# Numerator copies ahead of the next scaled state, and a second numerator bank in the first pass, in a hybrid mLSTM / HGRN2 layer

### Which function is being tuned?

```
s = einsum('bhtk,bhsk->bhts', q, k) * D
num = einsum('bhts,bhsv->bhtv', s, v) + g * einsum('bhtk,bhkv->bhtv', q, C)
den = sum(s, -1) + g * einsum('bhtk,bhk->bht', q, n)
h = num / max(abs(den), exp(-m_t))
C_new = decay * C + einsum('bhs,bhsk,bhsv->bhkv', w, k, v)
hm = layernorm(h, m_ln)
hm = (hm * sigmoid(o) + m_skip * silu(conv(x))) * silu(z)
```

### Which lines change?

In `mlstm` of the ScalarE program, `num_copy` is called ahead of `m_state`. In pass 0 the numerators take banks 4 and 5 by turns, where they had bank 4 alone; in pass 1, where bank 5 holds the samples' numerator, they keep bank 4.

```diff
@@ tensor_program, m_out
-                b = hbank(ringN, ("n", p, h, i), a_out, p, h, i)
+                b = hbank(ringN[p], ("n", p, h, i), a_out, p, h, i)
@@ scalar_program, num_copy
-                b = 5 if i == 8 else ringN.of("n", p, h, i)
+                b = 5 if i == 8 else ringN[p].of("n", p, h, i)
@@ scalar_program, mlstm
                 for A in range(37):
                     h, i = divmod(A, 8)
                     h2, i2 = divmod(A - 1, 8)
-                    if A < 32:
-                        m_state(p, h, i)
                     if 0 < A < 33:
                         num_copy(p, h2, i2)
                         if p == 1 and i == 0:
                             num_copy(p, h2, 8)
+                    if A < 32:
+                        m_state(p, h, i)
                     if A > 0 and h2 < 3:
                         tok(p, h2 + 1, i2)
@@ rings
-        ringN, ringS, ringC = Ring("N", [4], table), Ring("S", [5], table), Ring("C", [6], table)
+        ringN = [Ring("N0", [4, 5], table), Ring("N1", [4], table)]
+        ringS, ringC = Ring("S", [5], table), Ring("C", [6], table)
```

### What does the profiler show before the change?

How to read it: one execution, slowest core, us unless ns; L and a number is a source line. 1 busy time by engine, 2 the same in 40 slices (tenths; PEclk the granted TensorE clock), 3 DMA queues, 4 the chain that set the end, 5 groups by cost and what they waited for, 6 DMA issues and landing times.

```text
span 1295.9 us, 22311 instructions; the slowest of 8 cores (1280.4 to 1295.9 us)
## 1 busy us (share of the span) xinstructions
PE 966.9 (75%) x5354; PEld 508.2 (39%) x5354; DVE 689.0 (53%) x1610; ACT 534.0 (41%) x1134; POOL 374.2 (29%) x458
## 2 busy tenths in 40 slices
PE   3989878875788763887987778877646767777397
PEld 2446434432344321443454444544433433334143
DVE  4333555552455653462356676666425576777425
ACT  3554555553453330343554555555324322232023
POOL 4121323222114443100123333333231354454400
PEclk9997999996797876898988898988767887897599
DMA  9261221221413233922513433334324434222273
GB/s 208 74 114 17 36 46 35 33 34 17 65 34 50 34 50 87 275 99 65 98 27 91 96 90 64 78 79 98 84 64 91 100 97 119 70 82 70 90 176 146
DMA packets 78807, 106.36 MB, mean 82 GB/s; under 512 B 4731, under 2 KB 63739, under 8 KB 78558
## 3 DMA queue, kind: packets, MB, share of 16 engines
q0 software_dynamic: 16960, 39.85, 19.3%
q1 hardware_dynamic: 61726, 65.08, 15.8%
HBM read 117.78 MB, written 26.98 MB: 112 GB/s over the span
## 4 chain that ended last, share of the span: by engine, by line
PE 46%; DVE 19%; issue 16%; ACT 10%; POOL 4%; DMA 3%; DVEq 2%; POOLq 1%; ACTq 1%; SPq 0%
PE bank L610 19%; PE bank L786 7%; PE bank L656 5%; DVE s_AC L1519 3%; PE bank L705 2%; PE bank L642 2%; DMA s_xtO<-x 2%; DVE s_t1t L1402 1%; PE bank L450 1%; DVE s_SG L1572 1%; DVE s_CF L1349 1%; POOL s_SQ L1824 1%; DVE s_st L1365 1%; PE bank L492 1%; DVE s_t1t L1407 1%
## 5 line engine op out<-in xcount | busy, mean ns | idle before, releaser
L610 PE MATMUL bank<-s_xnT,s_wr 128*128 128x384 bf16 (+1 forms) x1920 | 446.1, 387 | 90.6 <-ACT s_QS L970 26.8
L610 PEld LDWEIGHTS bank<-s_xnT,s_wr 128*128 128x128 bf16 x1920 | 192.5, 106 | 280.6 <-issue 170.9
L1047 ACT ACTIVATE s_Stt<-s_SG,s_Rt 128x128 f32<-128x128 f32 x120 | 48.1, 401 | 207.0 <-DVE s_SG L1572 187.8
L1824 POOL TENSOR_TENSOR s_SQ<-s_Oh 128x384 bf16<-128x384 f32 (+1 forms) x40 | 38.2, 955 | 199.3 <-ACT s_Oh L1059 179.4
L1777 POOL DMA_DIRECT2D s_wr<-w_seq x60 | 35.5, 591 | 202.0 <-PE bank L610 125.1
L1572 DVE SCALAR_TENSOR_TENSOR s_SG<-s_SG,s_Rt,bank 128x128 f32<-128x128 f32 x128 | 43.9, 343 | 76.2 <-PE bank L709 43.8
L905 ACT ACTIVATE s_Cd<-s_CF,s_DECb 128x257 bf16<-128x257 f32 x60 | 30.7, 512 | 113.7 <-DVE s_CF L1349 113.7
L1519 DVE TENSOR_TENSOR_SCAN s_AC<-s_msk,s_A 128x384 f32<-128x384 bf16 (+1 forms) x40 | 42.4, 1059 | 44.8 <-ACT s_A L988 44.7
L705 PE MATMUL bank<-s_Stt,s_QMf 128*128 128x128 f32 x240 | 58.6, 329 | 10.1 <-ACT s_Stt L1047 9.9
L1815 POOL TENSOR_TENSOR s_QMf<-s_QS,s_A 128x512 f32<-128x512 bf16 (+2 forms) x40 | 45.4, 1143 | 67.9 <-ACT s_Rt L1001 54.4
L1928 POOL TENSOR_TENSOR s_XA<-s_t1t,s_zb 128x768 bf16<-128x768 f32 (+1 forms) x20 | 36.6, 1829 | 97.8 <-DVE s_t1t L1407 62.9
(11 more groups left out here) (261 smaller groups left out, 2018.4 us busy)
## 6 DMA issues: line engine op xcount, KB each, us to landing
s_wr<-w_seq POOLq DMA_DIRECT2D x60, 512.0 KB, 5.6
s_Y<-x SPq DMA_DIRECT2D x17, 512.0 KB, 14.0
y<-s_Y SPq DMA_DIRECT2D x17, 512.0 KB, 2.7
s_Sst<-sS SPq DMA_DIRECT2D x16, 512.0 KB, 5.0
sSo<-s_Sst SPq DMA_DIRECT2D x16, 512.0 KB, 4.1
s_Cst<-sC SPq DMA_DIRECT2D x16, 512.0 KB, 4.0
sCo<-s_Cst SPq DMA_DIRECT2D x16, 512.0 KB, 3.0
s_xtO<-x SPq DMA_DIRECT2D x9, 512.0 KB, 11.8
```

The costliest lines, as they stand in the source:

```text
L610: m = e.matmul(banks[b][:, 0:n], lhsT=wr[:, slot, k, :], rhs=xnT[:, k, c0:c0 + n], start=k == 0, stop=k == 7)
L1047: e.activation(func=AF.Copy, out=Stt[i % 2][:], in_=SG[:, h, :], scale=Rt[h % 2][:, i:i + 1]).then_inc(*a_tile.up(p, h, i, "St"))
L1824: e.tensor_tensor(out=SQ[:, 0:t1 - t0, :], in0=Oh[:, o:o + t1 - t0, :], in1=Oh[:, o:o + t1 - t0, :], op=ALU.mult).then_inc(*g_post.up(p, h ...
```

### What were the times without the change?

| what | value |
|---|---|
| median of 3 runs | 1298.72 us (1294.74 to 1341.01) |
| profiled execution | 1297.39 us |
| span of its slowest core (core 7) | 1295.9 us |
| spans of the eight cores | 1280.4 to 1295.9 us |
| busy share of that span: TensorE, weight loads, VectorE, ScalarE, POOL | 75%, 39%, 53%, 41%, 29% |
| mean granted TensorE clock of the cores | 0.863 to 0.876 |
| chain that ended last, by engine | TensorE 46%, VectorE 19%, nothing visible 16%, ScalarE 10%, POOL 4%, DMA 3% |

### Faster or slower?

Run time went down by 3.0%.

The changed kernel takes 1257.28 us (median of 4 runs, 1256.26 to 1262.05) against 1297.76 us of the kernel before in the same session (median of 4): ratio 0.9703, 95% interval 0.9666 to 0.9739. So 38 to 42 us were gained; 31.5 were forecast, as 1267 with the range 1256 to 1282; the time lies 1.3 us above the lower edge. In some executions of either kernel the cores of a die run some per cent longer at a lower granted clock; the ratios leave these executions out.

What follows compares the result with a forecast made beforehand. VectorE's statistics wait some 0.9 us nearly every step for ScalarE's numerator copy, queued behind `Cd`, and hand the wait on to TensorE. First-pass waits 9.2, second-pass waits 17.3 and clock 5.0 sum to 31.5 us: median 1267, range 1256 to 1282.

Steps and rivals of the forecast that it cites:

- One sign of being wrong: ScalarE, both loops: the prediction would be wrong if a numerator copy was seen waiting with `Cd` behind it.
- The second numerator bank adds nothing: First-pass tail: with the copy early, even one bank would be free before its next matmul; no gain from the second.
- First pass, the waits: Head changes 2.7 us, mid-head stalls with gating 2.3, first stall (step 4) 0.6, tail 3.6: 9.2 us gained.
- First pass, the clock: Dense groups behind three of five long stalls keep TensorE's upper clock, 1.67 us each: 5.0 us, bounds 0 and 8.4.
- Second pass, the waits that pass whole: In 15 of 31 intervals between `CF` updates VectorE's 0.91 us wait is on the path: 13.6 us.
- I count nothing: Second pass, TensorE's clock: waits ahead of dense work shrink less than in the first pass, so no gain was counted.
- Second pass, the 16 other intervals: Of 31 intervals between `CF` updates, nothing passes in 8; in 8 others the middle was taken, 3.7 us.
- TensorE stays the bound: Rival: first-pass stalls give nothing, clock stays low; only the tail and second pass gain, 20.9 us, 1278; chance 0.27.
- More comes back: Rival: all five first-pass stalls keep the upper clock (8.4), eight middle second-pass intervals pass whole (7.3): 1260; chance 0.10.
- The copies are not early: Rival: a gate copy in ScalarE's in-order queue holds the numerator; only 0.26 us in perhaps 20 steps remains: 1293; chance 0.08.
- VectorE meets POOL: Rival: VectorE's L1385 and L1445 fall under POOL operations in both passes, costing up to 30.6 us: 1303; chance 0.05.
- my main case: Whole kernel: a gain of 26 to 36 us, with the predicted time of 1267; chance 0.50.

Runs made afterwards that it cites:

- e1: Changed kernel with one numerator bank in both passes, so the new ScalarE order alone: 1256.68 us, ratio 0.9677 to the kernel before.
- e2: Changed kernel with `m_state` called ahead of `num_copy` again, so the two banks alone: 1296.18 us, ratio 0.9999 to the kernel before.
- e6: Kernel before, with eight useless TensorE matmuls inside each of the five long first-pass stalls: 1290.80 us, ratio 0.9948.
- e9: Changed kernel submitted again unchanged, for a second profiled execution: 1257.34 us, ratio 0.9678 to the kernel before.
- e8: Kernel before, with a few useless TensorE matmuls in short second-pass waits ahead of the three low-clock intervals: 1292.41 us, ratio 0.9958.

### Why was the prediction right, and where its sizes were off?

- **What bounds, and the mechanism**: borne out. The statistics' wait for the numerator is gone (1.0 us, forecast under 8), and by e1 and e2 it is the order that does it. One sign of being wrong did show: in the second loop numerator copies wait some 19 us in all with a `Cd` behind them (longest 2.3, and 2.6 of it for POOL's `hn`). It costs little: `Cd` still starts within 0.15 us of its update's end in 28 of 31 steps, as before, and at the other three, the head changes, it comes 0.8 to 1.1 us later behind the gate copy, but those intervals are as long as before on the mean of the eight cores (22.8 us together). "The second numerator bank adds nothing" is e1.
- **First pass, the waits**: forecast 9.2. Counted from the update of `CF` before the gating step, the dense matmuls of the head changes come 0.93, 1.00 and 1.01 us earlier (0.91 forecast), those of the mid-head stalls 1.32 and 1.27 (1.17), the step-4 stall gave 0.9 (0.6) and the tail, the last seven intervals, 4.1 (3.6): 10.5. Most of the difference is the overlap of 0.08 that each wait had also taken; some of the tail's may be the clock, as its first interval lost 0.6 in e6 without the order.
- **First pass, the clock**: forecast 5.0 (three stalls of five). The rest of the loop's 15.7 is 5.2; in the profile two groups ran at the upper level, two began there and fell midway, and one was low. On the eight cores the clock stayed up in 14 of the 24 intervals of head changes and in 1 of the 16 of mid-head stalls, in none of the 40 before: the three I counted are the right kind, but not all of them. Which of them is not settled by the wait's length alone (e9). The price of one, 1.67, is e6's.
- **Second pass, the waits that pass whole**: 15 x 0.91 = 13.6 was forecast; 16 passed, 15.7 us.
- **Second pass, "I count nothing" for the clock**: the step that failed. I looked only at the wait right ahead of dense work, and took the row with 2.18 us and a full clock as a sign that shorter waits cost nothing. Three intervals had the low clock among several short waits. They gave 7.3 us (6.0 on the mean of the eight cores); the one with the 1.50 us at 1090.95 I had even named as one in which nothing passes. They looked bound by TensorE's dense groups, and were, at half the clock. e8 shows 5.1 us of it (3.9 on the mean) without the order.
- **Second pass, the 16 other intervals**: 3.7 forecast. Without those three, and the one that passed whole, 12 are left, and they lost 3.5 us, or 0.4 on the mean of the eight cores, where I had a gain. Two of them were held up 3.1 us by the gating's wait under POOL; the others differ as much between cores of one kernel. The two errors have opposite signs and cancel in part, which is luck: 19.5 against 17.3, or 21.1 on the mean.
- **The rivals.** "TensorE stays the bound" is out: the stalls gave 5.5 us and the clock nearly as much. "More comes back" had the time nearly right, 1260, but not the cause: the first pass's clock gave 5, not 8.4, and the middle intervals lost. "The copies are not early" is out by the timelines. "VectorE meets POOL" happened on a line that I had not named, L1407, and for 3.1 us in place of 30.6; L1385 (853 ns before, 854 after) and L1445 (684, 715) hardly moved.
- **The number.** The medians gained 40.5, the first pair of traces 35.3: that trace was of the longest run. The second one, with 40.2, bears out the medians. So the gain lies outside of my main case (26 to 36), and the range held by 1.3 us only.

### What carries over to other kernels?

In a queue that runs in order, put first the copy whose input is ready first: a copy behind a wait holds everything behind it on its engine and the engines that wait for it. When two copies on two engines end the same stalls a few tenths apart, move both; each alone shows little. And read the granted clock over the whole stretch in which TensorE works with short gaps, not only behind its longest wait, and on more than one core.

### What did the runs show of the hardware?

- A wait on VectorE costs its idle time and the overlap of 0.08 us with the instruction ahead of it: 0.91 idle, 1.00 lost.
- The lower clock came among four waits of 1.07, 0.57, 0.45 and 0.76 us on one core, before the last two of them, and did not come with 1.22, 0.57, 1.04 and 1.07 us on another; and it followed on one wait of 2.53 us but not on another of the same length (3.62 and 1.89 us for eight matmuls).
- Eight useless matmuls, 1.89 us, inside a stall kept the upper level for the work behind it at the three head changes on all eight cores, at the two mid-head stalls on three of eight (e6).
- A pair of VectorE's gating instructions takes 1.15 us alone, and took 2.79 and 2.59 under POOL's scaled sample states.
